# PEER pass with 96 tokens by gathered expert rows and 192 in the dense pass, in place of 80 and 208

## The chip, the cores and the metric

The kernel runs on one core of a Trainium2 chip. The metric is the device time of one execution in microseconds (us), lower is better. Engines in the profile: PE is TensorE's matmuls, PEld its weight loads, DVE VectorE, ACT ScalarE, POOL GpSimd, SP SyncE. One more execution is taken by the hardware profiler, and all rows below come from it.

## What is computed

One layer of a decoder for 288 tokens (256 of a prompt, 8 x 4 of samples) with 2048 channels, all in float32: a mixer of convolution and attention, then the PEER part, which takes most of the time:

```python
q = (tb @ wq).reshape(TOK_BLOCK, PEER_HEADS, 2, PEER_DK)
s = jnp.einsum('thpd,hpkd->thpk', q, keys)
sv, si = lax.top_k(s, PEER_TOPK)
...
eid = (i1 * PEER_NKEYS + i2).reshape(TOK_BLOCK, PEER_HEADS * PEER_TOPK)
g = jax.nn.softmax(fv, axis=-1).reshape(TOK_BLOCK, PEER_HEADS * PEER_TOPK)
hid = jax.nn.gelu(jnp.einsum('td,ted->te', tb, u_tab[eid]), approximate=False)
return jnp.einsum('te,ted->td', g * hid, v_tab[eid])
```

Each token picks 8 x 16 = 128 of 16384 experts. An expert is one row of `u_tab` and one of `v_tab`, 2048 floats each. The result is added to the residual with a gate, and a last norm follows.

## The kernel before

**Stages.** Mixer and output projection to about 590 us; query projection and key scores to 707; top-k on VectorE to 782, beside some early matmuls; the gate stage to 857; the dense PEER pass to 2146; the last norm to 2168.

**Two ways for a token.** The first `ND` tokens (208) are done densely: against all 16384 experts, with a gate of zero for those that a token didn't pick. The last `NGT` tokens (80) are done with gathered rows: their 128 rows of u and of v are fetched for each token.

**The dense pass.** Every float32 weight is split in a hi and a lo part in a rounded format (hi by ScalarE, line 526, lo by VectorE, line 531). For a 128 x 128 block there are two matmuls, a *pair*: the hi block times the hi and lo parts of the activations side by side, 2 x 208 = 416 columns (lines 1760 and 1775), and the lo block times the hi part, 208 columns (1762 and 1777; 1759 and 1774 where the last two of a unit are swapped). Eight pairs are a *unit*. Weights come in loads of 1 MB, two units each, issued by SyncE to four buffers `raw_two`. The pass goes over 16 groups of 8 key rows; in each, `body` has 16 units of u (four quads) and 16 units of v. Units are numbered `n`, and a body starts at a multiple of 32.

**The gate stage.** It builds the dense gates in groups of 8 tokens (`G_GROUPS = ND // 8`): two one-hot tensors (VectorE line 2419 and others), a matmul, copies, and a store to memory in blocks of 16 tokens. GpSimd loads them again per body (`Gb`, line 791).

**Gathered tokens beside the units.** After unit `n` of a body, TensorE's `beside(n)` runs what two functions place there: at `spread_unit(t)` a token's row h is spread to all partitions (line 1800), and VectorE takes the dots with the gathered u rows `ug` (line 2459); at `token_unit(t)`, in pairs of tokens, the weighted sum over gathered v rows `vg` (line 1812). `ug` and `vg` have two buffers each. GpSimd issues all gathers in its own order (line 784): in the walk over `n` first, for each spread, a u gather once the dot of the same buffer is done (`dots_done`), then, for each value, a v gather once the buffer is used (`token_used`):

```python
for t in spreads_at(n):
    if t + 2 < NGT:
        pool.wait_ge(dots_done, t + 1)
        gather(ug[t % 2], u_rows, t + 2, ug_in[t % 2])
for t in tokens_at(n):
    if t + 2 < NGT:
        pool.wait_ge(token_used, t + 1)
        gather(vg[t % 2], v_rows, t + 2, vg_in[t % 2])
```

**The end.** When all gathered tokens are used, GpSimd loads the residual `x2` from memory (line 842). VectorE adds the gathered tokens' part to it (`residual_gathered`, lines 2477 to 2487, at unit `token_unit(NGT - 1) + 14 = 404`), adds the halves of the dense sums (line 2503, units 404 to 411) and the gated sums to the residual (line 2507, units 412 to 415). A last stage of 16 v units accumulates in `zb`, and line 2593 adds each to the residual.

Of the kernel before, what the change touches and what calls it, by code (L numbers as in the profile page):

```python
# [25 lines left out]
ALU = mybir.AluOpType  # L26
# [28 lines left out]
TB = 16  # L55


ND = 208
NGT = T - ND
TBLKS = ND // TB  # L60
GI = 8
# [34 lines left out]
AHEAD_BESIDE_G = KC * (AHEAD - AHEAD_TOPK)  # L96


NR = 64
NT = NGT - NR  # L100
ROWS = 2 * NR
BATCH_ENDS = (TS - 1, 2 * TS - 1, NGT - 1)


def spread_unit(t):

    return 14 * t // 3 - 20


def token_unit(t):  # L110

    return spread_unit((t | 1) + 9)


# [73 lines left out]
def layer_kernel(nc, xT_d, cT_d, glu0_d, w_ada_d, w_in_d, w_out_d, w_q_d, keys_d, u_d, v_d, u_rows, v_rows, ck_d, cv_d,  # L188
# [117 lines left out]
    vg = [at(f"vg{b}", [P, D], F32, peer + 76160 + 8192 * b) for b in range(2)]  # L306


    h_rows = [at(f"h_rows{b}", [P, 2, 512], F32R, (x_at + 14336, peer + 67968)[b]) for b in range(2)]
    h_tail = at("h_tail", [P, 512], F32R, peer + 72064)  # L310
    twice = [at(f"twice{i}", [P, KC, 2, NT], F32, zone + 45568 + 2048 * i if i < 4 else peer + 74112) for i in range(5)]
    pick_tail = at("pick_tail", [P, 4, NT], F32R, peer + 97024)
    lo_rows = at("lo_rows", [P, 1], F32, peer + 97280)
    ys = at("ys", [P, 512], F32, peer + 74112)
    y_kept = [at(f"y_kept{b}", [P, 4, P], F32, peer + 92544 + 2048 * b) for b in range(2)]
    x2 = at("x2", [P, KC, T], F32, peer + 51584)
    y_new = at("y_new", [P, KC, NGT], F32, peer + 76160)
    one1 = [at(f"one1_{b}", [P, 8, NK], F32, peer + 4096 * b) for b in range(2)]
    one2 = [at(f"one2_{b}", [P, 8, NK], F32, peer + 8192 + 4096 * b) for b in range(2)]
    stage = [at(f"stage{b}", [P, NK, TB], F32, peer + (51712, 16640)[b]) for b in range(2)]  # L320
# [17 lines left out]
    with ExitStack() as ctx:  # L338
# [387 lines left out]
        def _(pool):  # L726
# [47 lines left out]
            for i in range(5):  # L774
# [48 lines left out]
            for g in range(1, NG - 1):  # L823
                if 2 <= g < NG - 2:
                    pool.wait_ge(w_ready, PP * g + PP)
                    load_gates(g + 2)
                for n in range(32 * (g - 2), 32 * (g - 1)):
                    if n in (-16, -12):
                        t = (n + 16) // 4
                        pool.wait_ge(vb_free, 2 + KC + 8 + 4 * t)  # L830
                        gather(vg[t], v_rows, t, vg_in[t])
                    for t in spreads_at(n):
                        if t + 2 < NGT:
                            pool.wait_ge(dots_done, t + 1)
# [3 lines that stand above are left out]
                            pool.wait_ge(token_used, t + 1)  # L838
                            gather(vg[t % 2], v_rows, t + 2, vg_in[t % 2])

            pool.wait_ge(token_used, NGT)
            pool.dma_start(x2[:, :, :].rearrange("p k t -> p (k t)"), spill_d).then_inc(x1_in, 16)
            pool.wait_ge(v_out_done, 16)
            pool.wait_ge(k_out_done, 16)
            pool.wait_ge(y_out, 16 * 4)
# [2 lines left out]
        def _(act):  # L848
# [284 lines left out]
            for j in range(KC // 2):  # L1133
                b = j % 2
                if j == 2:
                    act.wait_ge(spilled, 16)
                    act.wait_ge(hs_turned, 1)
                    for b2 in range(2):
                        act.activation(h_rows[b2][:, :, :], vb[:, 2 * b2:2 * b2 + 2, :], ACT.Copy).then_inc(hs_copied, 1)
                if j == 3:  # L1140
                    act.wait_ge(hs_turned, 2)
                    act.activation(h_tail[:, :], vb[:, 2, :], ACT.Copy).then_inc(hs_copied, 1)
# [180 lines left out]
        def _(pe):  # L1323
# [301 lines left out]
            def q_pair(j):  # L1625
                project(pe, Q_WQ + j, j % 2, Z_WQ + 2 * j)

            def key_scores(j):

                pe.wait_ge(qp_copied, j + 1)  # L1630
                if j >= 2:
                    pe.wait_ge(s_copied, j - 1)
                for hp in range(2 * j, 2 * j + 2):
                    for tt in range(2):
                        at_hp = NK * (2 * tt + hp % 2)
                        pe.matmul(vb[:, j % 2, at_hp:at_hp + NK], qpT[:, hp, P * tt:P * tt + P], keysT[:, hp, :],
                                  start=True, stop=True)
                    last = pe.matmul(vb[TS * (hp // 4):TS * (hp // 4) + TS, 3, NK * (hp % 4):NK * (hp % 4) + NK],
                                     qpT[:, hp, SEQ:T], keysT[:, hp, :], start=True, stop=True)
                last.then_inc(s_ready, 1)  # L1640

            for quarter in range(2):
# [25 lines left out]
            pe.wait_ge(keys_in, 16)  # L1668
            q_pair(2)
            pe.wait_ge(hs_split, 2)  # L1670
            turn_tokens(4, 2).then_inc(hs_turned, 1)
            key_scores(0)
            key_scores(1)
            for j in range(3, KC // 2):
                q_pair(j)
                key_scores(j - 1)
            key_scores(KC // 2 - 1)

# [110 lines left out]
            def spread_token(t):  # L1789
# [4 lines left out]
                else:  # L1794
                    pe.wait_ge(dots_done, t)
                i, tt = t // NT, t % NT
                rows = h_rows[i // 2][:, i % 2, :] if i < 4 else h_tail[:, :]
# [84 lines left out]
        def _(dve):  # L1882
# [421 lines left out]
                best_rows([(r, 16 * (r // 2) + 2 * j + r % 2) for r in range(4)], s_q[j % 2], j)  # L2304

            for j in range(KC // 2):
                if j >= 3:
                    best_keys(j - 3 if j == 3 else j - 2)
                if j == 3:
                    best_keys(1)  # L2310
                if j == 2:
# [6 lines left out]
                    for b2 in range(2):  # L2318
# [4 lines left out]
                if j == 3:  # L2323
                    dve.wait_ge(hs_copied, 3)
                    dve.scalar_tensor_tensor(h_tail[:, :], vb[:, 2, :], lo_rows[:, 0:1], h_tail[:, :].bitcast(F32),
                                             ALU.mult, ALU.subtract).then_inc(hs_split, 1)
                if j < KC // 2 - 1:
                    next_lo(Q_WQ, j)
                dve.wait_ge(qp_copied, j + 1)
# [140 lines left out]
            def residual_gathered():  # L2470

                dve.wait_ge(ys_turned, 3)
                dve.wait_ge(x1_in, 16)
                for j in range(4):
                    out = y_new[:, 4 * j:4 * j + 4, :]
                    for i, n in enumerate((TS, SEQ - ND - TS)):
                        mark(dve.tensor_tensor(out[:, :, TS * i:TS * i + n], y_kept[i][:, :, TS * j:TS * j + n],
                                               m_g5[:, 4 * j:4 * j + 4, 0:1].to_broadcast([P, 4, n]), ALU.mult))
                    last = vb[:, 2, :].rearrange("p (k t) -> p k t", k=4)
                    for i, y in enumerate((y_kept[1][:, :, TS * j + NT:TS * j + TS], last[:, :, TS * j:TS * j + NT])):  # L2480
                        gate = m_g5[:, 4 * j:4 * j + 4, 1 + DB // 2 * i:1 + DB // 2 * i + DB // 2]
                        at_t = SEQ - ND + NT * i
                        mark(dve.tensor_tensor(out[:, :, at_t:at_t + NT].rearrange("p k (b s) -> p k b s", s=DS),
                                               y.rearrange("p k (b s) -> p k b s", s=DS),
                                               gate.unsqueeze(3).to_broadcast([P, 4, DB // 2, DS]), ALU.mult))
                settle()
                mark(dve.tensor_tensor(x2[:, :, ND:T], x2[:, :, ND:T], y_new[:, :, :], ALU.add))

            def beside(n):
# [6 lines left out]
                                      gT[:, ND + 8 * i:ND + 8 * i + 8], ALU.mult).then_inc(w_s_ready, 1)  # L2496
                for t in tokens_at(n + 2):
                    column(t)
                if n == token_unit(NGT - 1) + 14:
                    residual_gathered()  # L2500
                if LAST_QUADS <= n < LAST_QUADS + 8:
                    k = 2 * (n - LAST_QUADS)
                    mark(dve.tensor_tensor(acc[:, k:k + 2, 0, :], acc[:, k:k + 2, 0, :], acc[:, k:k + 2, 1, :], ALU.add))
                if n >= LAST_QUADS + 8:
                    settle()
                    for k in range(4 * (n - LAST_QUADS - 8), 4 * (n - LAST_QUADS - 7)):
                        mark(dve.scalar_tensor_tensor(x2[:, k, 0:ND], acc[:, k, 0, :], m_g5[:, k, 0:1], x2[:, k, 0:ND],
                                                      ALU.mult, ALU.add))
# [33 lines left out]
            dve.wait_ge(g2_out[1], 16 * (TBLKS // 2))  # L2542
            weigh(0, 0, 0, None)
            split_lo(dve, Q_PEER, 2)
            weigh_lo(0, 0, 0)
# [171 lines left out]
```

## Time and profile before

| what | us |
|---|---|
| median of 3 runs | 2165.79 (2163.9 to 2167.68) |
| the profiled execution's own time | 2169.87 |
| its span | 2168.1 |
| TensorE busy in the span | 2102.4 (97%) |
| VectorE busy | 1648.4 (76%) |
| ScalarE busy | 920.5 (42%) |
| GpSimd busy | 330.4 (15%) |

The span runs from the first to the last instruction; the execution's own time has 1.8 us more around it. A row of a timeline gives start, duration, engine, line, operation, output<-inputs, and, in brackets, how long the engine sat idle before it and what ended that. A matmul's end is modelled and overlaps its successor, so the price of a matmul is read from start to start.

### The profile page before, as it was taken

The page shows a single profiled execution, that of the slowest core. Times are in us where ns is not written, and L with a number is a line of the kernel's source. Part 1 is how long each engine was busy: PE and PEld are TensorE (multiplying, and loading weights), DVE is VectorE, ACT ScalarE, POOL GpSimd, SP SyncE. Part 2 cuts the span into 40 slices and gives each one's busy share as a digit, 9 for nine tenths or more (in the row PEclk, how much of TensorE's full clock was granted, in tenths as well). Part 3 has the DMA queues.
Part 4 walks back from the last instruction along what each step waited for, and adds up shares of the span by engine and source line. Part 5 has one row for each costly group of instructions (what it writes and reads, how often), then busy time and mean ns, then how long its engine had stood idle before and what let it go on. Part 6 is the DMA issues. An engine that isn't in the chain of part 4 may idle for free.

```text
span 2168.1 us, 36717 instructions
## 1 busy us (share of the span) xinstructions
PE 2102.4 (97%) x14918; PEld 1886.7 (87%) x14918; DVE 1648.4 (76%) x2663; ACT 920.5 (42%) x1100; POOL 330.4 (15%) x292
## 2 busy tenths in 40 slices
PE   6999999899999999999999999999999999999996
PEld 2888888688799999999998999889999999899996
DVE  3576999544566999788878888787888888876686
ACT  3343333633532248444434434444344444444444
POOL 0000001200000046011222222223222222210000
PEclk9999999999999999999999999999999999999998
DMA  9978885988744465798899899998899999988853
GB/s 400 386 279 309 307 301 196 394 328 320 312 172 147 152 232 210 272 338 309 332 375 354 334 383 369 361 369 357 361 371 367 373 362 380 361 325 305 298 199 122
DMA packets 113329, 673.39 MB, mean 311 GB/s; under 512 B 12336, under 2 KB 13744, under 8 KB 50320
## 3 DMA queue, kind: packets, MB, share of 16 engines
q1 hardware_dynamic: 77184, 444.63, 53.9%
q0 software_dynamic: 33648, 219.49, 25.9%
q10 hardware_dynamic: 2336, 6.98, 0.8%
q8 instruction: 119, 1.95, 0.4%
q14 instruction: 42, 0.34, 0.0%
HBM read 649.10 MB, written 21.95 MB: 310 GB/s over the span
## 4 chain that ended last, share of the span: by engine, by line
PE 86%; DVE 7%; DMA 4%; ACT 1%; issue 1%; POOL 0%; SPq 0%; DVEq 0%; ACTq 0%
PE vb L1775 18%; PE vb L1760 15%; PE vb L1777 7%; PE vb L1762 6%; PE zb L606 5%; PE zb L608 5%; PE zb L607 5%; PE vb L1812 3%; PE vb L1349 2%; PE vb L1726 2%; PE zb L590 2%; PE zb L1800 2%; PE zb L592 1%; PE zb L591 1%; PE zb L1702 1%; DVE lo L531 1%
## 5 line engine op out<-in xcount | busy, mean ns | idle before, releaser
L526 ACT ACTIVATE hi<-raw_two 128x1024 fp32r<-128x1024 f32 x624 | 652.0, 1057 | 874.3 <-PE zb L608 211.4
L531 DVE TENSOR_TENSOR lo<-raw_two,hi 128x1024 fp32r<-128x1024 f32 x624 | 760.0, 1223 | 330.5 <-ACT hi L526 327.9
L1760 PE MATMUL vb<-act_hl,hi 128*128 128x416 f32 x1728 | 524.1, 369 | 0.7 <-DVE lo L531 0.7
L1775 PE MATMUL vb<-w_rest,hi 128*128 128x416 f32 x1440 | 465.1, 367 | 0.0
L1762 PE MATMUL vb<-act_hl,lo 128*128 128x208 f32 x1620 | 419.9, 259 | 0.0
L1760 PEld LDWEIGHTS vb<-act_hl,hi 128*128 128x128 f32 x1728 | 318.6, 188 | 24.0 <-issue 19.5
L1777 PE MATMUL vb<-w_rest,lo 128*128 128x208 f32 x1200 | 310.1, 258 | 0.0
L1762 PEld LDWEIGHTS vb<-act_hl,lo 128*128 128x128 f32 x1620 | 309.1, 191 | 0.2
L1775 PEld LDWEIGHTS vb<-w_rest,hi 128*128 128x128 f32 x1440 | 270.8, 188 | 1.5
L606 PE MATMUL zb<-act_hl,hi 128*128 128x288 f32 x768 | 230.6, 300 | 0.0
L784 POOL DMA_INDIRECT ug<-in_u_rows,idx x80 | 124.1, 1551 | 698.0 <-DVE hid_s L2459 667.0
L1777 PEld LDWEIGHTS vb<-w_rest,lo 128*128 128x128 f32 x1200 | 229.0, 191 | 0.0
L607 PE MATMUL zb<-act_hl,hi 128*128 128x288 f32 x768 | 225.9, 294 | 0.0
L608 PE MATMUL zb<-act_hl,lo 128*128 128x288 f32 x768 | 225.7, 294 | 0.0
L2459 DVE CUSTOM_DVE_ANT_0 ug<-ug,zb 128x2048 f32<-128x2048 f32 x80 | 182.6, 2282 | 1.0 <-PE zb L1800 0.6
L1775 PE MATMUL vb<-w_first,hi 128*128 128x416 f32 x480 | 161.8, 369 | 1.0 <-DVE w_rest L2451 0.9
L606 PEld LDWEIGHTS zb<-act_hl,hi 128*128 128x128 f32 x768 | 144.0, 187 | 16.4 <-issue 12.1
L607 PEld LDWEIGHTS zb<-act_hl,hi 128*128 128x128 f32 x768 | 145.1, 189 | 0.1
L608 PEld LDWEIGHTS zb<-act_hl,lo 128*128 128x128 f32 x768 | 144.9, 189 | 0.0
L2528 DVE TENSOR_TENSOR acc<-acc,vb 128x416 f32<-128x416 f32 x224 | 130.3, 582 | 10.8 <-PE vb L1775 9.5
L1777 PE MATMUL vb<-w_first,lo 128*128 128x208 f32 x480 | 124.1, 259 | 0.0
L784 POOL DMA_INDIRECT vg<-in_v_rows,idx x80 | 103.0, 1287 | 102.5 <-PE vb L1812 73.5
(325 smaller groups left out, 2941.4 us busy)
## 6 DMA issues: line engine op xcount, KB each, us to landing
raw_two<-in_v SPq DMA_DIRECT2D x128, 1024.0 KB, 8.2
raw_two<-in_u SPq DMA_DIRECT2D x112, 1024.0 KB, 8.3
raw_two<-in_w_in SPq DMA_DIRECT2D x40, 1024.0 KB, 6.0
ada_first<-in_w_ada SPq DMA_DIRECT2D x64, 512.0 KB, 9.4
ada_mid<-in_w_ada SPq DMA_DIRECT2D x64, 512.0 KB, 6.2
ada_late<-in_w_ada SPq DMA_DIRECT2D x64, 512.0 KB, 7.5
raw_two<-in_w_out SPq DMA_DIRECT2D x16, 1024.0 KB, 6.4
raw_two<-in_w_q SPq DMA_DIRECT2D x16, 1024.0 KB, 5.0
```

The lines of the kernel that those rows point to most:

```text
L526: act.activation(hi[s][:, :], raw[4 * (q % 2) + s], ACT.Copy).then_inc(hi_ready, 1)
L531: dve.tensor_tensor(lo[4 * (q % 2) + s][:, :], raw[4 * (q % 2) + s], hi[s][:, :].bitcast(F32), ALU.subtract) \
L606: pe.matmul(zb[:, bank, 0:T], w_h, act_hi[:, k, :], start=(k == 0), stop=False)
L607: pe.matmul(zb[:, bank, 0:T], w_h, act_lo[:, k, :], start=False, stop=False)
L608: last = pe.matmul(zb[:, bank, 0:T], w_l, act_hi[:, k, :], start=False, stop=(k == KC - 1))
L784: pool.indirect_dma_start(out=dst[:, :], out_offset=None, in_=rows_d, in_offset=bass.IndirectOffsetOnAxis(ap=idx[:, t:t + 1], axis=0)) \
L1760: last = pe.matmul(out[:, 0:2 * ND], w_h, act_hl[:, k, :, 0:ND], start=(k == 0), stop=(k == KC - 1))
L1762: last = pe.matmul(out[:, 0:ND], w_l, act_hl[:, k, 0, 0:ND], start=False, stop=False)
L1775: last = pe.matmul(out[:, 0:2 * ND], v_h, w[:, e % 2, :, :], start=(e == 0), stop=(e == GI - 1))
L1777: last = pe.matmul(out[:, 0:ND], v_l, w[:, e % 2, 0, :], start=False, stop=False)
L2459: dve.tensor_tensor_reduce(ug[b][:, :], ug[b][:, :], zb[:, :, :].rearrange("p j x -> p (j x)"), 1.0, 0.0, ALU.mult, ALU.add, hid_s[:, t:t ...
L2528: dve.tensor_tensor(acc[:, c, :, :], acc[:, c, :, :], sums, ALU.add).then_inc(vb_free, 1)
```

## The change

`ND` goes from 208 to 192 and `NGT` from 80 to 96. The dense matmuls become 384 and 192 columns wide; the gate stage has 24 groups and 12 blocks in place of 26 and 13. `spread_unit` puts the tokens 408/95 = 4.29 units apart in place of 14/3 = 4.67, with the last spread at unit 388 in place of 348. `token_unit` follows by the old rule up to token 87; the last four pairs are at 396, 401, 406 and 411. The load of the residual moves from behind the last value to behind the last dot, `residual_gathered` from unit 404 to 415, with three products per quarter in place of four. The rows of the gathered tokens now fill six blocks of 16: the sixth is turned by TensorE with the fifth, and two pairs of sample key scores move behind the fourth pair of query projections, since the bank is shared. Some buffers change places.

```diff
-ND = 208
+ND = 192
...
 def spread_unit(t):
 
-    return 14 * t // 3 - 20
+    return 408 * t // 95 - 20
 
 
 def token_unit(t):
 
+    if t >= NGT - 8:
+        return spread_unit(NGT - 1) + 8 + 5 * ((t - NGT + 8) // 2)
     return spread_unit((t | 1) + 9)
...
+                    if n == spread_unit(NGT - 1) + 1:
+                        pool.wait_ge(dots_done, NGT)
+                        pool.dma_start(x2[:, :, :].rearrange("p k t -> p (k t)"), spill_d).then_inc(x1_in, 16)
                     for t in spreads_at(n):
...
-            pool.wait_ge(token_used, NGT)
-            pool.dma_start(x2[:, :, :].rearrange("p k t -> p (k t)"), spill_d).then_inc(x1_in, 16)
             pool.wait_ge(v_out_done, 16)
...
-            turn_tokens(4, 2).then_inc(hs_turned, 1)
+            turn_tokens(4, 2)
+            turn_tokens(5, 3).then_inc(hs_turned, 1)
             key_scores(0)
             key_scores(1)
             for j in range(3, KC // 2):
                 q_pair(j)
+                if j == 3:
+                    pe.wait_ge(hs_split, 3)
+                    sample_key_scores(0)
+                    sample_key_scores(1)
                 key_scores(j - 1)
...
             for j in range(KC // 2):
+                if j == 3:
+                    dve.wait_ge(hs_copied, 3)
+                    dve.scalar_tensor_tensor(h_rows[2][:, :, :], vb[:, 2:4, :], lo_rows[:, 0:1],
+                                             h_rows[2][:, :, :].bitcast(F32), ALU.mult, ALU.subtract) \
+                        .then_inc(hs_split, 1)
                 if j >= 3:
                     best_keys(j - 3 if j == 3 else j - 2)
...
-                if n == token_unit(NGT - 1) + 14:
+                if n == token_unit(NGT - 1) + 4:
                     residual_gathered()
...
                 if n >= LAST_QUADS + 8:
                     settle()
+                    if n == LAST_QUADS + 8:
+                        dve.wait_ge(x1_in, 16)
```

GpSimd at the end of the pass, before (`ug`, `vg` are the gathers, `Gb` the gates of a body, `x` the residual):

```order
L784 DMA ug_210<-in_u_rows,idx 128x2048
L784 DMA vg_211<-in_v_rows,idx 128x2048
L784 DMA vg_212<-in_v_rows,idx 128x2048
L791 DMA Gb_236<-gates 128x13x128
L784 DMA vg_211<-in_v_rows,idx 128x2048
L784 DMA vg_212<-in_v_rows,idx 128x2048
```

Three more pairs of v gathers and the residual's load (line 842) follow. The same place now:

```order
L784 DMA ug_210<-in_u_rows,idx 128x2048
L784 DMA vg_211<-in_v_rows,idx 128x2048
L784 DMA vg_212<-in_v_rows,idx 128x2048
L834 DMA x_226<-x_spill 128x4608
L784 DMA vg_211<-in_v_rows,idx 128x2048
L784 DMA vg_212<-in_v_rows,idx 128x2048
```

The residual's load now stands ahead of the last four pairs of v gathers; the u gathers go on until five pairs before the end, and the last gates are loaded before that.

VectorE where the residual of the gathered tokens ends, before (`y_new` holds the gated values, `lo` the lo half of weights, `acc` the dense sums):

```order
L2477 TENSOR_TENSOR y_new<-y_kept_224,m_g_74 128x4x32
L2477 TENSOR_TENSOR y_new<-y_kept_225,m_g_74 128x4x16
L2483 TENSOR_TENSOR y_new<-y_kept_225,m_g_74 128x4x16
L2483 TENSOR_TENSOR y_new<-vb,m_g_74 128x4x16
L2487 TENSOR_TENSOR x_226<-x_226,y_new 128x16x80
L2503 TENSOR_TENSOR acc<-acc 128x2x208
L531 TENSOR_TENSOR lo_53<-raw_two_49,hi_61 128x1024
L2503 TENSOR_TENSOR acc<-acc 128x2x208
L531 TENSOR_TENSOR lo_54<-raw_two_49,hi_62 128x1024
```

Three more such quarters stand ahead of these rows, and 16 lo halves follow until the last units of the pass. Now:

```order
L2491 TENSOR_TENSOR y_new<-y_kept_224,m_g_74 128x4x32
L2491 TENSOR_TENSOR y_new<-y_kept_225,m_g_74 128x4x32
L2494 TENSOR_TENSOR y_new<-vb,m_g_74 128x4x32
L2499 TENSOR_TENSOR x_226<-x_226,y_new 128x16x96
L2521 SCALAR_TENSOR_TENSOR x_226<-acc,m_g_74,x_226 128x192 x4
L531 TENSOR_TENSOR lo_56<-raw_two_50,hi_64 128x1024
L2458 TENSOR_TENSOR w_f<-gl_206,Gb_236 128x384
L2465 TENSOR_TENSOR w_rest_202<-w_f,w_rest_202 128x2x192
L531 TENSOR_TENSOR lo_57<-raw_two_51,hi_61 128x1024
L2607 SCALAR_TENSOR_TENSOR x_226<-zb,m_g_74,x_226 128x192 x2
```

The thirteen operations now stand behind the halves' sums, directly ahead of the last gated sum, of a lo half and of the weighing (lines 2458 and 2465) for the last v stage.

## Rows read from the trace of the kernel before

**Rows 1.** The page: span, and busy time of the engines.

```profile
span 2168.1 us, 36717 instructions
PE 2102.4 (97%) x14918; PEld 1886.7 (87%) x14918; DVE 1648.4 (76%) x2663; ACT 920.5 (42%) x1100; POOL 330.4 (15%) x292
```

**Rows 2.** TensorE's waits, 860 to 2150: line, cause: total us, times, longest.

```profile
PE vb L1812 <- DMA vg<-in_v_rows,idx: 2.5, 1, 2.5
PE zb L1775 <- DVE lo L531: 1.7, 2, 1.0
```

**Rows 3.** Windows: stretch, us, busy PE, PEld, DVE, ACT, POOL, clock, DMA share, GB/s.

```profile
1203.50:1280.00 76.50, 76.50 (x524) 69.32 (x525) 60.73 (x74) 32.60 (x37) 17.35 (x13) 1.00 0.92 364
1495.00:1515.00 20.00, 20.00 (x139) 17.67 (x138) 17.25 (x21) 9.33 (x11) 4.68 (x5) 1.00 1.01 415
1180.00:1186.00 6.00, 6.00 (x36) 5.94 (x36) 3.07 (x4) 1.37 (x2) 3.55 (x3) 0.86 0.84 309
```

**Rows 4.** Timeline of TensorE, one v unit: start us, us, engine, line, operation.

```profile
2070.20 0.35 PE L1775 MATMUL vb<-w_first,hi 128*128 128x416 f32 x1
2070.39 0.26 PE L1777 MATMUL vb<-w_first,lo 128*128 128x208 f32 x1
2070.48 0.37 PE L1775 MATMUL vb<-w_first,hi 128*128 128x416 f32 x1
2070.69 0.26 PE L1777 MATMUL vb<-w_first,lo 128*128 128x208 f32 x1
2070.78 0.37 PE L1775 MATMUL vb<-w_rest,hi 128*128 128x416 f32 x1
...
2072.60 0.35 PE L1775 MATMUL vb<-w_first,hi 128*128 128x416 f32 x1
```

**Rows 5.** Timeline of TensorE, 288-column matmuls: first and last of 37 starts.

```profile
559.85 0.30 PE L606 MATMUL zb<-act_hl,hi 128*128 128x288 f32 x1
...
564.61 0.30 PE L606 MATMUL zb<-act_hl,hi 128*128 128x288 f32 x1
```

**Rows 6.** Timeline of weight loads: eight in succession, each for 9 columns.

```profile
26.25 0.97 PEld L1359 LDWEIGHTS vb<-consts,ada_row 128*128 128x128 f32 x8 [0.84 <-issue]
```

**Rows 7.** Chain that ended last: value matmuls of token pairs, start us, us.

```profile
1203.45 1.85 PE vb L1812 x16
...
1255.27 1.85 PE vb L1812 x16
...
1279.98 1.85 PE vb L1812 x16
```

**Rows 8.** The page's groups: the dots with gathered u rows.

```profile
L2459 DVE CUSTOM_DVE_ANT_0 ug<-ug,zb 128x2048 f32<-128x2048 f32 x80 | 182.6, 2282 | 1.0 <-PE zb L1800 0.6
```

**Rows 9.** Timeline of GpSimd's gathers, and landing of `vg` from 1200 to 1930.

```profile
1259.71 1.68 POOL L784 DMA_INDIRECT ug<-in_u_rows,idx  x1 [11.60 <-DVE hid_s L2459]
...
1262.94 1.29 POOL L784 DMA_INDIRECT vg<-in_v_rows,idx  x1 [0.31 <-issue]
...
2019.10 1.93 POOL L784 DMA_INDIRECT vg<-in_v_rows,idx  x1 [20.48 <-PE vb L1812]
2021.34 0.94 POOL L784 DMA_INDIRECT vg<-in_v_rows,idx  x1 [0.30 <-issue]
...
DMA to landing us min/median/max: 8.1/12.7/17.1
```

**Rows 10.** Timeline of TensorE: the value matmuls that waited.

```profile
1177.94 1.70 PE L1812 MATMUL vb<-vg,w_col 128*32 128x512 f32 x8 [2.47 <-DMA vg<-in_v_rows,idx]
```

**Rows 11.** One-hot operations of the gate stage: duration, first and last start.

```profile
L2419 DVE TENSOR_TENSOR one<-consts,i2T x26: 1209/1212/1215, 784.1 to 852.4; 128x1024 f32<-128x1024 f32 x26
```

**Rows 12.** Timeline of TensorE: one block of token rows turned.

```profile
629.10 1.08 PE L1660 MATMUL vb<-consts,twice 128*32 128x128 f32 x32
```

**Rows 13.** Timeline at the end: the residual's last operation, and a wait of TensorE.

```profile
2080.03 1.49 DVE L2487 TENSOR_TENSOR x<-x,y_new 128x1280 f32<-128x1280 f32 x1
...
2111.25 0.43 PE L1775 MATMUL zb<-w_first,hi 128*128 128x416 f32 x1 [0.99 <-DVE lo L531]
```

More of the change, by code:

```diff
@@ L96 @@
 AHEAD_BESIDE_G = KC * (AHEAD - AHEAD_TOPK)
-NR = 64
-NT = NGT - NR
-ROWS = 2 * NR
+NT = 16
 BATCH_ENDS = (TS - 1, 2 * TS - 1, NGT - 1)
 def spread_unit(t):
-    return 14 * t // 3 - 20
+    return 408 * t // 95 - 20
 def token_unit(t):
+    if t >= NGT - 8:
+        return spread_unit(NGT - 1) + 8 + 5 * ((t - NGT + 8) // 2)
     return spread_unit((t | 1) + 9)
@@ L306, in layer_kernel @@
     vg = [at(f"vg{b}", [P, D], F32, peer + 76160 + 8192 * b) for b in range(2)]
-    h_rows = [at(f"h_rows{b}", [P, 2, 512], F32R, (x_at + 14336, peer + 67968)[b]) for b in range(2)]
-    h_tail = at("h_tail", [P, 512], F32R, peer + 72064)
+    h_rows = [at(f"h_rows{b}", [P, 2, 512], F32R, (x_at + 14336, peer + 67968, peer + 72064)[b]) for b in range(3)]
     twice = [at(f"twice{i}", [P, KC, 2, NT], F32, zone + 45568 + 2048 * i if i < 4 else peer + 74112) for i in range(5)]
+    twice += twice[0:1]
     pick_tail = at("pick_tail", [P, 4, NT], F32R, peer + 97024)
     lo_rows = at("lo_rows", [P, 1], F32, peer + 97280)
-    ys = at("ys", [P, 512], F32, peer + 74112)
+    ys = at("ys", [P, 512], F32, peer + 49536)
     y_kept = [at(f"y_kept{b}", [P, 4, P], F32, peer + 92544 + 2048 * b) for b in range(2)]
@@ L319, in layer_kernel @@
     one2 = [at(f"one2_{b}", [P, 8, NK], F32, peer + 8192 + 4096 * b) for b in range(2)]
-    stage = [at(f"stage{b}", [P, NK, TB], F32, peer + (51712, 16640)[b]) for b in range(2)]
+    stage = [at(f"stage{b}", [P, NK, TB], F32, peer + (16640, 51712)[b]) for b in range(2)]
     G_first = at("G_first", [P, 2, TBLKS, GI * TB], F32, peer + 76160)
@@ L773, in _ @@
             pool.dma_start(spill_d, xT[:, :, :].rearrange("p k t -> p (k t)")).then_inc(spilled, 16)
-            for i in range(5):
+            for i in range(6):
                 if i == 4:
@@ L1141, in _ @@
                     act.wait_ge(hs_turned, 2)
-                    act.activation(h_tail[:, :], vb[:, 2, :], ACT.Copy).then_inc(hs_copied, 1)
+                    act.activation(h_rows[2][:, :, :], vb[:, 2:4, :], ACT.Copy).then_inc(hs_copied, 1)
                 if j < KC // 2 - 1:
@@ L1626, in q_pair, with sample_key_scores @@
                 project(pe, Q_WQ + j, j % 2, Z_WQ + 2 * j)
+            def sample_key_scores(j):
+                for hp in range(2 * j, 2 * j + 2):
+                    last = pe.matmul(vb[TS * (hp // 4):TS * (hp // 4) + TS, 3, NK * (hp % 4):NK * (hp % 4) + NK],
+                                     qpT[:, hp, SEQ:T], keysT[:, hp, :], start=True, stop=True)
+                return last
             def key_scores(j):
@@ L1635, in key_scores @@
                         at_hp = NK * (2 * tt + hp % 2)
[L1636 to L1639, printed above, removed]
+                        last = pe.matmul(vb[:, j % 2, at_hp:at_hp + NK], qpT[:, hp, P * tt:P * tt + P],
+                                         keysT[:, hp, :], start=True, stop=True)
+                if j >= 2:
+                    last = sample_key_scores(j)
                 last.then_inc(s_ready, 1)
@@ L1796, in spread_token @@
                 i, tt = t // NT, t % NT
-                rows = h_rows[i // 2][:, i % 2, :] if i < 4 else h_tail[:, :]
+                rows = h_rows[i // 2][:, i % 2, :]
                 for j in range(4):
@@ L2475, in residual_gathered @@
                     out = y_new[:, 4 * j:4 * j + 4, :]
[L2476 to L2485, printed above, removed]
+                    for i in range(2):
+                        mark(dve.tensor_tensor(out[:, :, TS * i:TS * i + TS], y_kept[i][:, :, TS * j:TS * j + TS],
+                                               m_g5[:, 4 * j:4 * j + 4, 0:1].to_broadcast([P, 4, TS]), ALU.mult))
+                    last = vb[:, 2, :].rearrange("p (k t) -> p k t", k=4)[:, :, TS * j:TS * j + TS]
+                    mark(dve.tensor_tensor(out[:, :, SEQ - ND:NGT].rearrange("p k (b s) -> p k b s", s=DS),
+                                           last.rearrange("p k (b s) -> p k b s", s=DS),
+                                           m_g5[:, 4 * j:4 * j + 4, 1:NC].unsqueeze(3).to_broadcast([P, 4, DB, DS]),
+                                           ALU.mult))
                 settle()
@@ L2541, in _ @@
             two_lo(Q_PEER, 0)
-            dve.wait_ge(g2_out[1], 16 * (TBLKS // 2))
+            dve.wait_ge(g2_out[0], 16 * (TBLKS // 2))
             weigh(0, 0, 0, None)
```

4 lines of the change are left out of this document (removed).

## The prediction

> **What bounds the kernel now.** I read the busy shares first, then TensorE's waits in the dense pass, then single rows. TensorE is busy 97% of a span of 2168.1 us [rows 1]. In the dense pass (860 to 2150 us) it waits for others only a few us in all; the longest two items are 2.5 us for a gathered v row and 1.7 us for a lo half [rows 2]. A stretch of 28 units with three token pairs (1203.5 to 1280 us) shows TensorE busy in all of its 76.50 us, VectorE 60.73, the transfers at a share of 0.92 and 364 GB/s [rows 3]. So the end is set by the number of matmuls and the price of each, and any gain must shorten those without making another engine late.
>
> **The unit.** In the rows of one v unit a hi matmul of 416 columns starts at 2070.48, its lo matmul of 208 at 2070.69, the next hi at 2070.78: 0.30 us a pair. From the first matmul of the unit to the first of the next it is 2072.60 - 2070.20 = 2.40 us, eight pairs [rows 4]. The dense pass has 480 units (56 quads of u and 16 groups of 16 for v, over 16 expert groups), 3840 pairs.
>
> **Columns: 416 to 384 and 208 to 192.** What a column costs: 36 matmuls of 288 columns go from 559.85 to 564.61, 132 ns each [rows 5]; the unit's first hi matmul, which follows another hi, goes from 2070.20 to the next start at 2070.39, 190 ns for 416 columns [rows 4]. (190 - 132)/128 is 0.45 ns a column. 32 columns fewer on the hi matmul are 14.4 ns. The lo matmul may give nothing: what starts after it needs another weight block, and eight weight loads with 9-column matmuls behind them take 0.97 us, which is 111 ns a load with the last one's 0.19 taken off [rows 6]. 208 columns at 0.45 are only 94 ns, so the 300 ns of a pair read as 190 of hi and 110 of a weight load that the lo matmul doesn't cover. If that floor holds, the 16 columns fewer on lo are hidden already. I take 14.2 ns a pair: 3840 pairs give **-54.5 us** (-51 to -57 by the rounding of the rows), and a unit of 2.29 us. Without a floor all 48 columns count, 21.5 ns a pair, -82 us; that is a rival below.
>
> The Trainium skill, "TensorE: Matmul & The Clock Gate", section "Back-to-back issue gap", gives an isolated matmul N/2.4 + 2.5 ns; by it 48 columns fewer would be 20 ns a pair, -77 us, the rival's side. Its section "LDWEIGHTS (loading the stationary operand)" has P/1.2, 107 ns for 128 columns, near the 111 of the row, and by that the lo matmul gives nothing. No row here has a pair of another width, so the trace leaves the two open.
>
> **Sixteen more gathered tokens.** Value matmuls start at 1203.45 and, three pairs later, at 1279.98 [rows 7]. Of these 76.53 us 28 units take 67.2; 9.33 stay for six tokens, 1.555 us each (spread, value, the seams). All of it is TensorE's own: 16 x 1.555 = **+24.9 us**. VectorE gets 16 more dots of 2.28 us [rows 8]. A pair of tokens comes every 25.5 us now with VectorE busy 79%; with 8.59 units between pairs instead of 9.33 it comes every 8.59 x 2.29 + 3.11 = 22.8 us, and VectorE's work in it, 4.7 us of dots and 14.3 of the rest, is 84%. That stays hidden on average; I put 2 us down for lo halves that come late where a dot lies in front of one (0 to 6).
>
> **Gathers closer together.** This is the change's real price. GpSimd issues in order; a v gather stands behind the next u gather, which waits for the dot of the token before: the u gather at 1259.71 had waited 11.60 us, and the second v gather left at 1262.94 [rows 9], 5.8 us after the value matmuls that freed the buffers (1255.27 + 1.85) [rows 7]. Landing takes 8.1/12.7/17.1 us (least, median, longest) [rows 9], so the row is there 18.5 us after use by the median and 22.9 by the longest. The new table puts pairs 9 units apart 26 times and 8 units 17 times. By the sum above these are 23.7 and 21.4 us from start to start; the second token of a pair is needed 0.9 us less after the end of the former use, 22.8 and 20.5. In today's spacing (24.71 us at the least, from 1255.27 to 1279.98 [rows 7]) one wait is seen, 2.47 us at 1177.94 [rows 10]. The second row of a pair goes out behind the first, so it lies in the upper half of landings; with loops spread evenly from 18.5 to 22.9 the 8-unit gaps miss by 2.4 x 2.4/(2 x 4.4) = 0.65 us on average, 11 us for 17 of them, the 9-unit gaps by nothing. A wait also has an echo: in the 6 us after that one the granted clock was 0.86 on average [rows 3], about 1 us lost; I add 3 us. The last four pairs are 4, 5, 5, 5 units apart, 9 to 11.5 us. There no u gather stands in front any more: the two v gathers at the end of before are issued 2.2 us apart, the first as the buffer comes free [rows 9], so a row is there about 2.2 + 0.9 + 8.1 = 11 us after use at best. I put 4 us on that end, with the residual's load of 2.36 MB issued right in front of these gathers. A higher transfer rate makes landing slower: a pair of tokens moves 8.59 units x 0.524 MB + 0.23 of gates + 4.19 of rows = 8.9 MB in 22.8 us, 391 GB/s against 364 today; the rows show 415 where the engines are full (share 1.01) [rows 3]. 2 us for that. Together **+20 us**, from +3 (landings by the median, only the end) to +45 (loops 1.5 us longer: 8-unit gaps miss by 1.9, 9-unit by 0.45).
>
> **Gate stage.** VectorE sets its step: 26 one-hot operations from 784.1 to 852.4, 2.73 us a group [rows 11]. Two groups fewer: **-5.5 us** (-4 to -5.5). The narrower early matmuls in front of it lie beside the top-k of VectorE and give nothing.
>
> **Key scores and the sample rows.** One more block of tokens is turned; the block at 629.10 takes 1.08 us [rows 12]. The moved sample scores are the same matmuls later. Their new wait (for the third split of token rows) stands behind a whole pair of projections, and what it waits for, a copy and a subtraction, falls beside that pair. VectorE now does that subtraction ahead of its first key searches; queued behind it are the lo halves of the next query weights, which could come late by the subtraction's own length, under 1 us. **+1 us** (0 to 2).
>
> **The tail.** Before, the residual of the gathered tokens (last operation at 2080.03, 1.49 us [rows 13]; about 4 us with the gate products in front) falls 30 us ahead of the last lo halves and TensorE doesn't wait. Now it stands in front of the last lo of the last u quad and of its weighing, at unit 415. Just there TensorE already waits, 0.99 us at 2111.25 [rows 13]: no slack. Some 3.8 us of VectorE go straight onto it, less what the following units take back from waits of their own. **+3 us** (0.5 to 4). GpSimd's load of the residual itself is early enough: it is issued some 25 units, over 50 us, before that point.
>
> **The sum** against the profiled execution's own 2169.87 us (span 2168.1 and 1.8 around it): -54.5 + 24.9 + 2 + 20 - 5.5 + 1 + 3 = -9.1. That execution is 4.1 above the median of the runs, 2165.79, from which I count: **2156.7 us**. With the stall term at its lower end it is 2140, at its upper 2182. About 0.2% (4.3 us) is what a measurement of this kernel can tell from no change.
>
> **Rivals.**
> - *The gathers become the bound (slower).* If the loop of a v pair, buffer freed to row landed, is 22 us or more instead of about 20.7, every pair waits and the new spacing can't be kept. The deciding point: stalls above 29 us in all cancel the gain; at 33 to 50 the time is 2170 to 2187. For it: landings to 17.1 us, the one stall already there, its echo in the clock. Against: the loop paces itself, a late pair gives the next more time.
> - *The transfers can't go faster than now (slower).* If a stretch can't take more than its 364 GB/s, a pair of tokens takes 8.9 MB / 364 = 24.5 us in place of 22.8; 43 gaps x 1.7 = 73 us in place of the stalls, about 2210. Against it stand 20 us at 415 GB/s [rows 3].
> - *No floor under the lo matmul.* -82 us of columns; the pair interval falls to 22.3 us, which adds some 8 us of stalls: 2165.79 - 82 + 24.9 + 28 - 1.5 + 2 = 2137.
>
> The Trainium skill, "DMA: Bandwidth & Descriptors", section "Where 436 GB/s comes from", lets about 358 GB/s of HBM bind such transfers; by it a pair of tokens takes 24.9 us and the second rival holds. The 415 of the row is above it, so I give it little.
>
> **Chances.** The forecast's mechanism (floor holds, stalls of 3 to 29 us) 0.63: 2140 to 2166, of which 0.47 below 2161.5 and 0.16 within 0.2%. No floor 0.13, faster. Gathers as bound 0.19, of which 0.02 within 0.2%. Transfers 0.05. So faster 0.60, same 0.18, slower 0.22. Range 2133 to 2182: it takes in most of the no-floor case and the gathers' case up to stalls of 45 us.
>
> **What would show it.** Pairs of 0.286 us and units of 2.29 in the rows of after show the floor (0.279 or less: none). Waits of the value line for vg: some 15 us in all, most in front of 8-unit gaps, one or two in the last four pairs. The one-hot rows: 24 instead of 26, 2.73 apart. At the end a wait of the last v stage for lo of about 4.5 us in place of 0.99. Wrong would be: waits for vg above 29 us, transfers at share 1 in every body, lo waits in the middle of bodies, or a clock below full speed outside the waits.

## The result, and the profile after

| | before | after |
|---|---|---|
| median of 20 runs each, us | 2167.76 | 2175.16 |
| profiled execution's own time | 2169.87 | 2178.42 |
| its span | 2168.1 | 2176.6 |

The ratio after to before is 1.0029, with a 95% interval of 1.0018 to 1.0039: slower, by some 6 us by the ratio (the medians lie 7.4 apart). The forecast was 2156.7 and faster. The time lies in the range given, but only because the range took in the first rival's case; the forecast itself had the wrong sign.

The page and TensorE's waits from 855 to 2160 us, beside [rows 1, 2]:

```profile
span 2176.6 us, 37205 instructions
...
PE 2081.0 (96%) x15110; PEld 1849.5 (85%) x15110; DVE 1657.3 (76%) x2695; ACT 912.1 (42%) x1098; POOL 365.4 (17%) x320
```

```profile
PE vb L1825 <- DMA vg<-in_v_rows,idx: 27.5, 18, 3.9
PE zb L1788 <- DVE lo L531: 4.9, 1, 4.9
PE zb L1788 <- DVE x L2607: 1.0, 1, 1.0
```

TensorE works 21.4 us less than before, and yet the span is longer. One wait of 2.5 us for a v row has become 18 waits of 27.5 us in all (a row of waits gives the total in us, the times and the longest).

A clean unit, beside [rows 4]: 2078.46 - 2076.16 is 2.30 us, and a pair goes from 2076.43 to 2076.71.

```profile
2076.16 0.34 PE L1788 MATMUL vb<-w_first,hi 128*128 128x384 f32 x1
2076.34 0.25 PE L1790 MATMUL vb<-w_first,lo 128*128 128x192 f32 x1
2076.43 0.36 PE L1788 MATMUL vb<-w_first,hi 128*128 128x384 f32 x1
2076.63 0.25 PE L1790 MATMUL vb<-w_first,lo 128*128 128x192 f32 x1
2076.71 0.36 PE L1788 MATMUL vb<-w_rest,hi 128*128 128x384 f32 x1
...
2078.46 0.34 PE L1773 MATMUL vb<-act_hl,hi 128*128 128x384 f32 x1
```

The chain around one of the waits (pieces in order of time: start, us, what) tells how a v row comes late:

```profile
1490.10 10.90 DMA raw_two<-in_v
1501.02 1.07 ACT hi L526
...
1503.26 1.22 DVE lo L531
1504.48 0.47 DVE zs L2441
1504.94 2.19 DVE ug L2473
...
1507.42 1.72 POOL ug L784
...
1509.45 1.27 POOL vg L784
...
1511.02 17.00 DMA vg<-in_v_rows,idx
...
1528.15 1.06 PE vb L1825 x8
```

Read it backwards. TensorE waits for a row whose gather went out at 1511.02. GpSimd was held by the u gather before it, that one by a dot (2473), the dot by lo halves ahead of it on VectorE, these by ScalarE's hi half, and that by a load of weights. Before, the chain of the dense pass was TensorE's own; TensorE's share of the chain that ended last fell from 86% to 33%, and gathered v rows hold 10%.

Where the time went, from the start-to-start times of all TensorE rows between the first and the last dense matmul. "Dense" is each dense matmul at the median of its kind, "slow" what single ones took above it by over 25 ns, "idle" gaps between matmuls, "tokens" all steps into, within and out of spread and value matmuls without their gaps.

| us | ahead of the pass | dense | slow | idle | tokens | behind |
|---|---|---|---|---|---|---|
| before | 856.5 | 1137.9 | 10.7 | 7.3 | 133.5 | 22.1 |
| after | 851.3 | 1086.0 | 18.5 | 35.1 | 165.7 | 20.2 |
| difference | -5.2 | -51.9 | +7.8 | +27.8 | +32.2 | -1.9 |

In versions without the waits (below) the tokens take 160.5; so 27.0 of the 32.2 are the 16 tokens, and I put the other 5.2 down to value matmuls at a slow clock. The clock's part is then 7.8 + 5.2 = 13 us. The difference counts and not "slow" itself: in both kernels some 10 us of "slow" are single steps at full clock, and only the rest, about 1 us before and 8.5 after, begins where the granted clock is at 0.50. Windows of 20 us show where the clock fell (columns as in [rows 3]); the third has a wait of 0.95 us at 1528 and keeps its clock:

```profile
1420.00:1440.00 20.00, 15.57 (x92) 12.56 (x92) 11.97 (x17) 4.12 (x4) 5.23 (x4) 0.83 0.94 378
1260.00:1280.00 20.00, 17.48 (x111) 16.14 (x112) 10.71 (x14) 5.41 (x6) 3.55 (x3) 0.91 0.89 346
1528.00:1548.00 20.00, 19.85 (x139) 18.61 (x140) 17.05 (x21) 6.85 (x7) 6.46 (x4) 1.00 0.90 357
```

### The profile page after: what moved, and what is told of

It reads as the page before. It is cut to its first block, busy times and chain, and to the rows that moved or that the text cites. A ratio compares the mean times of both kernels' runs of the same rounds, so it can differ in the third digit from the quotient of the medians.

```text
span 2176.6 us, 37205 instructions
## 1 busy us (share of the span) xinstructions
PE 2081.0 (96%) x15110; PEld 1849.5 (85%) x15110; DVE 1657.3 (76%) x2695; ACT 912.1 (42%) x1098; POOL 365.4 (17%) x320
## 4 chain that ended last, share of the span: by engine, by line
PE 33%; DMA 17%; DVE 5%; POOL 2%; issue 2%; ACT 1%; DVEq 0%; SPq 0%; ACTq 0%
DMA vg<-in_v_rows,idx 10%; PE vb L1773 10%; PE vb L1788 9%; PE vb L1775 4%; DMA raw_two<-in_u 4%; PE vb L1790 4%; DMA raw_two<-in_v 3%; PE vb L1825 2%; DVE lo L531 2%; DVE ug L2473 2%; PE zb L1788 1%; POOL ug L784 1%; ACT hi L526 1%; PE zb L1813 1%; POOL vg L784 1%
## 5 line engine op out<-in xcount | busy, mean ns | idle before, releaser
L1773 PE MATMUL vb<-act_hl,hi 128*128 128x384 f32 x1728 | 504.2, 363 | 0.7 <-DVE lo L531 0.7
L1788 PE MATMUL vb<-w_rest,hi 128*128 128x384 f32 x1440 | 451.7, 363 | 0.0
L1775 PE MATMUL vb<-act_hl,lo 128*128 128x192 f32 x1620 | 403.7, 249 | 0.0
L1773 PEld LDWEIGHTS vb<-act_hl,hi 128*128 128x128 f32 x1728 | 319.1, 188 | 27.8 <-issue 18.2
L1790 PE MATMUL vb<-w_rest,lo 128*128 128x192 f32 x1200 | 304.9, 254 | 0.0
L784 POOL DMA_INDIRECT ug<-in_u_rows,idx x96 | 147.7, 1539 | 770.7 <-DVE hid_s L2473 756.6
L2473 DVE CUSTOM_DVE_ANT_0 ug<-ug,zb 128x2048 f32<-128x2048 f32 x96 | 219.0, 2281 | 1.0 <-PE zb L1813 0.9
L1788 PE MATMUL vb<-w_first,hi 128*128 128x384 f32 x480 | 158.6, 367 | 1.0 <-DVE w_rest L2465 0.9
L2542 DVE TENSOR_TENSOR acc<-acc,vb 128x384 f32<-128x384 f32 x224 | 122.8, 548 | 22.5 <-PE vb L1788 22.4
L784 POOL DMA_INDIRECT vg<-in_v_rows,idx x96 | 118.6, 1235 | 83.3 <-PE vb L1825 50.4
L1825 PE MATMUL vb<-vg,w_col 128*32 128x512 f32 x768 | 98.5, 615 | 27.5 <-DMA vg<-in_v_rows,idx 27.5
```

What stands on the lines that cost most here:

```text
L784: pool.indirect_dma_start(out=dst[:, :], out_offset=None, in_=rows_d, in_offset=bass.IndirectOffsetOnAxis(ap=idx[:, t:t + 1], axis=0)) \
L1773: last = pe.matmul(out[:, 0:2 * ND], w_h, act_hl[:, k, :, 0:ND], start=(k == 0), stop=(k == KC - 1))
L1775: last = pe.matmul(out[:, 0:ND], w_l, act_hl[:, k, 0, 0:ND], start=False, stop=False)
L1788: last = pe.matmul(out[:, 0:2 * ND], v_h, w[:, e % 2, :, :], start=(e == 0), stop=(e == GI - 1))
L1790: last = pe.matmul(out[:, 0:ND], v_l, w[:, e % 2, 0, :], start=False, stop=False)
L1825: last = pe.matmul(vb[TS * j:TS * j + TS, 2, :], w_col[b][:, :], vg[b][:, 512 * j:512 * j + 512], start=(t % TS == 0), stop=(t in BATCH_ENDS))
```

## The experiments

All times below are medians, with the runs of the kernel before on the same chip beside them. Two theories stood: *order* (a v gather queues behind a u gather that waits for a dot) and *rate* (the transfers are near what they can do, so rows land late).

**The v gathers first.** In the changed kernel GpSimd issues a unit's v gathers ahead of its u gather.

```diff
+                    for t in tokens_at(n):
+                        if t + 2 < NGT:
+                            pool.wait_ge(token_used, t + 1)
+                            gather(vg[t % 2], v_rows, t + 2, vg_in[t % 2])
                     for t in spreads_at(n):
...
-                    for t in tokens_at(n):
...
```

> The changed kernel, with one edit in GpSimd's order: at a unit the v gathers are issued ahead of the u gather. Theory (order): a v gather stands behind a u gather that waits for a dot, which costs 5 to 6 us of the 20.5 us between the use of a v buffer and the landing of its next row. Without it the value line's waits for v rows fall from 27.5 us to under 5, the granted clock stays at 1.00 through the pass, and the time falls from about 2175 to about 2140. Rival (rate): the gathers are late because the transfers run near what the engines can move; issued earlier they only take longer to land, over 15 us of waits stay, and the time is 2165 to 2178.

2153.52 against 2168.06; ratio 0.9927 (0.9907 to 0.9947). Waits from 850 to 2160, the landing of `vg` from 1200 to 1930 (after: 8.1/13.6/18.5), and a long window:

```profile
PE vb L1788 <- DVE acc L2542: 5.6, 3, 2.6
PE vb L1825 <- DMA vg<-in_v_rows,idx: 4.6, 2, 3.9
PE zb L1788 <- DVE lo L531: 3.4, 1, 3.4
```

```profile
DMA to landing us min/median/max: 5.6/9.2/16.6
```

```profile
1203.50:1433.00 229.50, 229.37 (x1622) 206.02 (x1620) 190.26 (x234) 99.23 (x112) 52.43 (x43) 1.00 0.98 390
```

The wait for v rows is gone but for the end (4.6 us in the last four pairs), as *order* had it, though the time fell by 22 us and not by 35. VectorE's sums and lo halves are now late in places (13.1 us of idle time between dense matmuls against 7.5), and the clock did not stay at 1.00: it fell at three waits, of 2.65 us for a sum, 3.89 at the last pairs and 3.37 at the tail. Of the 15.1 us of slow dense matmuls only 3.3 are at that clock; the rest are steps at full clock, as in the kernel before. The last row also settles the second rival: 390 GB/s over 229.5 us, at a share of 0.98. The transfers can go faster than the 364 of before (the changed kernel moved 378 in the same window); they are nearly full.

**The same edit in the kernel before.**

> The kernel before (80 gathered tokens, 208 dense) with the same edit in GpSimd's order. Order: its one wait of 2.47 us for a v row and the slower clock behind it go, about 3 us, 2163 to 2165. Rival (rate): no difference. A gain above 10 us would mean that the order costs something else than waits for v rows.

2168.76 against 2168.06; ratio 0.9999 (0.9988 to 1.0010): nothing. Neither a gain of 3 us nor one above 10 is seen. The v wait is 0.2 us, and the idle time stays (7.5 us against 7.3), as other waits take its place. The order costs nothing until the tokens come closer, so it is not an edit that was owed anyway.

**Shorter u rows.** The order as in the changed kernel, but less to move.

```diff
+            half_rows = u_rows.rearrange("e (h d) -> (e h) d", h=2)
...
-                            gather(ug[t % 2], u_rows, t + 2, ug_in[t % 2])
+                            gather(ug[t % 2][:, 0:D // 2], half_rows, t + 2, ug_in[t % 2])
```

> The changed kernel with u rows of half the length gathered after the first two tokens (other data, used twice by the dot, whose products go to the bank that it reads); the output is another. A pair of tokens then moves about 7.8 MB in place of 8.9, less than 391 x 22.75, about 345 GB/s, below the kernel before; the order of gathers is as in the changed kernel. Rival (rate): waits for v rows fall to under 8 us, time about 2150. Order: the issue still comes 5 to 6 us after use; landing is a little shorter, waits stay above 12 us, time 2160 to 2175.

2148.01 against 2168.06; ratio 0.9908 (0.9882 to 0.9933).

```profile
PE vb L1827 <- DMA vg<-in_v_rows,idx: 5.9, 3, 3.9
PE zb L1790 <- DVE lo L531: 3.7, 1, 3.7
```

```profile
1203.50:1433.00 229.50, 228.15 (x1614) 204.95 (x1614) 191.14 (x235) 99.12 (x112) 61.20 (x43) 1.00 0.90 347
```

Here *rate* is right with both its numbers, though the gather is still issued 6.3 us after use and the dot takes as long as before (2292 ns against 2281). So neither theory is the cause alone: either edit takes the waits away.

**The new spacing alone,** with 80 tokens and 208 columns.

```diff
-    return 14 * t // 3 - 20
+    return 408 * t // 95 - 20
```

> The kernel before (80 gathered tokens, 208 dense) with the changed kernel's spacing alone: tokens 408/95 units apart, so pairs come every 8 or 9 units of 2.40 us, 22.3 and 24.7 us. With loops as measured in the changed kernel (20.5 us in the mean, deviation 2.7) some 13 us of waits for v rows, and 3 us of clock: 2178 to 2184, though no token was added. If waits stay under 5 us, it is the narrower units (21.4 us for 8) and not the spacing that decides, and the time is 2164 to 2170.

2172.38 against 2168.06; ratio 1.0014 (1.0003 to 1.0025). 5.4 us of waits for v rows, not 13, 0.4 us over the line that I had drawn, and a time between the two that I had named. Closer spacing alone costs some 3 us while a unit lasts 2.40 us.

One table holds these four and the two kernels, worked out from the rows of GpSimd's issues, of landings and of value matmuls between 1080 and 1930 us. All times count from the end of the former use of a pair's buffers, and concern the second row; "needed" is by the prediction's rule (8 or 9 units, in the kernel before 9 or 10).

| us | issued | landed, mean | deviation | needed | waits for v rows in the pass |
|---|---|---|---|---|---|
| before | 6.0 | 20.6 | 1.8 | 23.8 / 26.2 | 2.5 |
| spacing alone | 5.5 | 19.5 | 3.0 | 21.4 / 23.8 | 5.4 |
| after | 5.7 | 20.5 | 2.7 | 20.5 / 22.8 | 27.5 |
| v first | 1.0 | 12.2 | 2.3 | 20.5 / 22.8 | 4.6 |
| half u rows | 6.3 | 18.9 | 1.4 | 20.5 / 22.8 | 5.9 |
| before, v first | 1.1 | 12.0 | 3.8 | 23.8 / 26.2 | 0.2 |

After, half of the rows of 8-unit gaps land later than they are needed. The waits of the last four pairs are in the last column too: 4.2 us after, 4.6 with v first and 4.6 with half u rows, so in these two versions hardly anything else is left. The loop is a sum, of the queue and of the landing; 1.6 us less in the mean, with half the deviation, is enough to be rid of most waits, and the order takes 8.3 off. Of these 8.3, 4.7 are the queue (issued at 1.0 and not at 5.7) and 3.6 a shorter landing. I read the second part as the u row that no longer goes out just ahead of the v rows; no run tests that by itself.

**The floor of the lo matmul.**

```diff
-                            last = pe.matmul(out[:, 0:ND], w_l, act_hl[:, k, 0, 0:ND], start=False, stop=False)
+                            last = pe.matmul(out[:, 0:ND // 2], w_l, act_hl[:, k, 0, 0:ND // 2], start=False, stop=False)
```

(and likewise in the three other places)

> The changed kernel with the lo matmuls of the dense pass at 96 columns in place of 192: half of the tokens lose the lo part, the output is another. If a weight load sets the lo matmul's slot, a pair stays at 0.287 us and a unit at 2.29 to 2.30. If columns count at 0.45 ns each, a pair falls by 43 ns, a unit to 1.95 us, and the dense pass by up to 165 us, as far as the other engines follow.

```profile
1305.32 0.41 PE L1773 MATMUL vb<-act_hl,hi 128*128 128x384 f32 x1
1305.56 0.21 PE L1775 MATMUL vb<-act_hl,lo 128*128 128x96 f32 x1
1305.61 0.41 PE L1773 MATMUL vb<-act_hl,hi 128*128 128x384 f32 x1
```

A pair with 96 columns on lo takes 0.29 us, and the table's "dense" is 1085.4 against 1086.0. The floor holds: between 96 and 192 the lo matmul's columns are free, and the third rival is out. That it is the weight load which fills the slot is still read from its 111 ns [rows 6], which fit. The one run took 2190.62, 12 us more than the profiled run of after: the idle time is the same (35.6 against 35.1), but "slow" is 26.7 in place of 18.5 and the tokens 170.9 in place of 165.7. Its mean granted clock is 0.976 against 0.983. Time and clock lie outside all 20 runs of the changed kernel (up to 2181.34 us, from 0.983), but it is a single run, and why the clock fell more is not shown.

**The tail.** The residual of the first 64 gathered tokens goes to unit 404, that of the last 32 behind the last weighing.

```diff
-                if n == token_unit(NGT - 1) + 4:
-                    residual_gathered()
+                if n == LAST_QUADS:
+                    residual_kept()
...
             for g in range(2, NG - 1):
                 body(g, g % 2)
+            residual_last()
             settle()
```

> The changed kernel; the residual of the first 64 gathered tokens is gated and added at unit 404, and only the last 32 tokens' part is left, behind the last weighing. If the thirteen operations in front of the last lo half cost what the wait shows (4.9 us in place of 0.99 and 0.68), the wait falls to about 1 us and the time by 3 to 6 us, with the clock that fell behind it: 2169 to 2172. If something else is late there (the weights' transfers), the time stays at 2175.

2172.31 against 2168.80; ratio 1.0009 (0.9996 to 1.0022). In the changed kernel the last operation of the thirteen ends where the wait ends but for a gated sum and the lo half:

```profile
2116.55 1.76 DVE L2499 TENSOR_TENSOR x<-x,y_new 128x1536 f32<-128x1536 f32 x1
2118.34 1.41 DVE L2521 SCALAR_TENSOR_TENSOR x<-acc,m_g,x 128x192 f32<-128x192 f32 x4
2119.67 1.22 DVE L531 TENSOR_TENSOR lo<-raw_two,hi 128x1024 fp32r<-128x1024 f32 x1
```

With the split TensorE waits from 2060 to 2165 for these alone, and the 4.9 us are gone:

```profile
PE vb L1825 <- DMA vg<-in_v_rows,idx: 4.3, 2, 3.9
PE zb L1788 <- DVE x L2618: 1.6, 1, 1.6
```

The place is shown; the time's interval still touches that of the changed kernel.

**The residual's load later.**

```diff
-                    if n == spread_unit(NGT - 1) + 1:
+                    if n == token_unit(NGT - 7):
```

(and behind the v gathers of that unit)

> The changed kernel; the load of the residual (2.36 MB) is issued behind the v gathers of unit 396 in place of ahead of those of unit 392. If it is what made the row of the pair at unit 396 land 4 us later than those of the next pairs (14.5 us after use against 10.2 and 12.2), the waits of 0.3 and 3.9 us there fall to under 1 us, and the time by 4 to 6 us. If the last u gather in front of them is the cause, nothing changes.

2173.31 against 2168.80; ratio 1.0013 (1.0000 to 1.0026). The waits for v rows are 23.2 us in all; at the end of the pass 1.8 and 1.6 us are left at two pairs, where there were 0.3 and 3.9 at one, and not under 1 us. The load mattered there, for 1 us and not 4; the time's difference from the changed kernel is not clear.

**The three edits together.**

> The changed kernel with three edits together: v gathers ahead of the u gather at a unit, the residual of the first 64 gathered tokens at unit 404, its load behind the v gathers of unit 396. If the three costs are apart, this is the best version: about 2175 - 36 - 4 - 2 = 2133, faster than the kernel before by 1.5%.

2149.54 against 2168.80; ratio 0.9910 (0.9896 to 0.9924): 19 us faster than the kernel before and 26 faster than the changed one, though not the 2133 expected.

```profile
PE vb L1788 <- DVE acc L2552: 5.1, 4, 2.6
PE vb L1825 <- DMA vg<-in_v_rows,idx: 3.7, 2, 2.1
PE vb L1773 <- DVE lo L531: 2.8, 4, 1.2
PE zb L1788 <- DVE x L2618: 1.6, 1, 1.6
```

Idle is 14.4, slow 12.4, tokens 160.5.

**What is left in it,** by taking half of the u rows away there too.

> The version with the three edits (v gathers first, residual split, its load later), and u rows of half the length as in the run with half u rows (the output is another). What is open: the three edits leave some 14 us of waits in the pass, most of them for sums and lo halves of VectorE. If the rate of transfers makes the weights, and by them VectorE, late there, these fall to under 7 us and the time to about 2138. If VectorE itself is too full, they stay above 10 us and the time stays at 2147 to 2150.

2141.40 against 2168.55; ratio 0.9874 (0.9858 to 0.9891). 8 us faster, and yet idle is 12.9 us in the profiled execution, where I had drawn a line at 10 us for a VectorE that is itself too full; the time lies between the two that I had named. The lo waits fell from 2.8 to 0.4, those for the sums (5.1 and 5.2) did not move. The transfers make some lo halves late; what makes the sums late stays open, as does most of the 8 us, which the two profiled executions (2147.8 and 2143.2 us) don't show in full.

**The load one pair later still.**

```diff
-                    if n == token_unit(NGT - 7):
+                    if n == token_unit(NGT - 5):
```

> The version with the three edits, with the residual's load one pair of tokens later, behind the v gathers of unit 401. If that load is what still delays two of the last pairs' rows (waits of 1.6 and 2.1 us), one of them goes: 2 us less, 2147 to 2148. If the distance of 4 and 5 units alone is too short for a row, nothing changes.

2156.79 against 2168.55; ratio 0.9942 (0.9920 to 0.9964), worse than the version with the three edits by 7. One of the two waits for v rows did go (2.2 us are left of 3.7), but I had looked at the gathers only. The load now lands behind unit 404, and there VectorE's split residual waits for it, with the lo halves queued behind:

```profile
2071.18 1.71 DVE L2491 TENSOR_TENSOR y_kept<-y_kept,m_g 128x128 f32<-128x128 f32 x8 [11.74 <-DMA x<-x_spill]
```

TensorE's wait for a lo half there is 8.6 us.

## Why the prediction was wrong

**Columns.** -54.5 forecast, -51.9 measured. The floor under the lo matmul was right: the run with narrow lo matmuls shows that their columns are free, and a unit takes 2.30 against 2.29. The Trainium skill's P/1.2 for a weight load ("TensorE: Matmul & The Clock Gate", section "LDWEIGHTS (loading the stationary operand)") agrees with a weight load as the floor: 107 ns by it, 111 in [rows 6].

**Sixteen tokens.** +24.9 forecast, +27.0 without the clock's part.

**Gathers closer together.** This is the step that failed: "+20 us" was 11 us of waits in 8-unit gaps, "the 9-unit gaps by nothing", 4 at the end and 3 of clock, with 2 for the rate. The profile gives 17.9 us in 9 of the 8-unit gaps, 5.4 in 6 of the 9-unit gaps and 4.2 at the end, 27.5, and 13 us of clock, a part of it behind the tail's wait. Less the 2.5 us of waits that were there before, that is 38 us in place of 20: the 18 us more are what turned a gain of 9 into a loss of some 8 in the profiled executions; the misses of the other terms nearly cancel.

The mean of the loop was right (20.5 against 20.7), and so was its path. Two terms were mis-sized. The first is the spread: I laid loops evenly between the median and the longest landing, a deviation of 1.3 us; measured are 2.7, so that 9-unit gaps wait too. An estimate from the table above, with loops in a normal distribution around 20.5 us with a deviation of 2.7, gives some 18 us for the 8-unit gaps and 8 for the 9-unit ones, so the spread alone is enough for the size. In the kernel before the deviation is 1.8; what raised it to 2.7 stays open. (The upper bound has a slip: loops 1.5 us longer miss by 1.7 and 0.3 us by the prediction's own working, not 1.9 and 0.45.)

The longest single waits are those of pairs whose first row is late too, since the second lands 5 us behind it (20.5 against 15.4 in the mean). There are two such pairs, one in the last four and this one:

```profile
1426.53 1.07 PE L1825 MATMUL vb<-vg,w_col 128*32 128x512 f32 x8 [0.52 <-DMA vg<-in_v_rows,idx]
1431.50 1.94 PE L1825 MATMUL vb<-vg,w_col 128*32 128x512 f32 x8 [3.91 <-DMA vg<-in_v_rows,idx]
```

The second mis-sized term is the echo in the clock, for which one case before gave 1 us and I put down 3: there were four waits for v rows of 2.8 us and more here, and one of 4.9 us at the tail, and each comes with a stretch at a granted clock of 0.50.

**Gate stage.** -5.5 with +1 for the key scores: the pass begins 5.2 us earlier, and the 24 one-hot operations still come every 2.75 us. The two groups fewer are shown by these rows; the +1 is not, as the pass begins anywhere between 846.9 and 854.1 us in the traces of versions with the same code ahead of it.

```profile
L2433 DVE TENSOR_TENSOR one<-consts,i2T x24: 1208/1211/1214, 783.9 to 847.2; 128x1024 f32<-128x1024 f32 x24
```

**Tail.** +3 forecast; the wait is 4.9 us where there were 0.99 [rows 13] and 0.68, +3.2. The 2 us for late lo halves in the pass did not come. Behind the pass 1.9 us were saved that I had not counted: the norm is alike, but from the issue of the output to the end it is 13.0 us before (2155.11 to 2168.1) and 11.0 after (2165.63 to 2176.6).

**The rivals.** The first had the price and not the condition. Its line, stalls above 29 us in all, was crossed with 27.5 us of v waits and 13 of clock. But its loop of 22 us or more did not come: the mean is 20.5, 18 waits stand against 48 pairs, and the new spacing was kept. What stood against it in the prediction held as well: behind a late pair the next one has time (a loop of 25.0 us, with the wait of 3.91, was followed by one of 13.6). It had 0.19, and that its 2170 to 2187 holds the measured time is in part luck. The profile held the warning: needed 20.5 against landed 20.7, in 17 gaps, is no margin. I should have asked what the wait costs when a loop misses on every second gap. For the second, the 358 GB/s of the Trainium skill ("DMA: Bandwidth & Descriptors", section "Where 436 GB/s comes from") don't bind here: in a window of 229.5 us the changed kernel moved 378, and with the v gathers first 390.

## What to carry to other kernels

Where a buffer's reload goes round a loop of several in-order queues, compare the loop's mean and its spread with the time until the data is needed, one by one for each kind of gap; when the two are equal, half of the gaps wait, and the gain of shorter work is given back. Before making the period shorter, take out of the loop what needn't stand in it (here the u gather ahead of the v gather, an edit that brings nothing at the old period and 22 us at the new). And a load that is moved later must be followed to everything that is queued behind its reader.

## What the runs showed of the hardware that was not expected

- Waits of TensorE cost more than their length. In the changed kernel four waits for v rows of 2.8 to 3.9 us, and the 4.9 us at the tail, each came with a stretch at a granted clock of 0.50, the lower of its two levels (1.2 GHz), that began in the wait or with the matmuls behind it; from 1430.6 us, shortly before the wait of 3.91 ended, to 1437.4 it was 0.50 throughout. That is some 13 us more than before in all. Waits of 1.8 us and less in this kernel had no such stretch; in other runs those between went either way (2.65 us with the v gathers first had one, 2.54 us with the tail split had none).
- With half the lo columns, at the same pace of pairs and with about the same waits (28.8 us for v rows against 27.5), the clock fell more: 0.976 in the mean against 0.983, some 13 us. This is a single run.
- A v row that is issued ahead of the u gather lands in 9.2 us, behind it in 13.6 (medians from 1200 to 1930 us), while the transfers' rate rose from 378 to 390 GB/s (from 1203.5 to 1433 us).
